# Gate steps and the inner tile of a gated FFN kept in PSUM, and a weight sum moved from GpSimd to VectorE

### What does this kernel compute?

```python
DEPTH, D_MODEL, FFN_HIDDEN = 2, 1024, 2816      # tokens: 512 of the prompt + 32 of the sample

def rmsnorm(x, g):
    return x * lax.rsqrt(jnp.mean(x * x, axis=-1, keepdims=True) + EPS) * g

def half_ffn(x, g, w_gu, w_down):
    gate, up = jnp.split(rmsnorm(x, g) @ w_gu, 2, axis=-1)
    return x + FFN_RESIDUAL * ((jax.nn.silu(gate) * up) @ w_down)

for l in range(DEPTH):
    x = half_ffn(x, ffn1_norm[l], ffn1_w_gu[l], ffn1_w_down[l])
    x = token_mix(x, ...)       # projections, three kinds of attention, output projection
    x = half_ffn(x, ffn2_norm[l], ffn2_w_gu[l], ffn2_w_down[l])
y = rmsnorm(x, final_norm)
```

### Which lines change?

The gate's two halves stay in the PSUM banks of their products. VectorE adds to them there, multiplies them by rstd there (two steps of 128x272 a pair, scale_gate), and ScalarE's SiLU reads them from there in two halves, writing one half to SBUF. The second product with rstd is taken out of the pair; the down product's result is multiplied by rstd instead (one step of 128x544 a job, 64 jobs), and a second step adds it to x. The inner tile (h) is written to PSUM and split from there in two halves. GpSimd makes S1, S2 and S4; VectorE makes S3 (third_sum, 128x512, from SBUF to SBUF). Two waits of TensorE (products 5 and 2 of pair n+2) are for the split tile of pair n instead of for the gate sums of pair n. The norm's sum, root and reciprocal come later in a phase's first cycle. The sums of tokens take the scaled copy of only half of the tiles from ScalarE and apply the gain in VectorE's own step for the others, and t_hi and t_lo of the sums 2 to 4 are made in two steps. In the opening of the kernel these steps are made for four tiles at once, from a buffer b_first, in another order.

```diff
...
+            def token_sums_b(l, which, kk, column, lap=0):
+
+                if kk >= 2:
+                    act.wait_ge(t2_made, nth(t2_made, l, t_count(which, kk - 2) + lap * KD))
+                place = up if kk % 2 else gate
+                nc.scalar.activation(place[:, :], x[:, kk, :], ACT.Copy, scale=column).then_inc(b_set, 1)
...
                 else:
+                    act.wait_ge(t2_made, nth(t2_made, l, count))
+                    nc.scalar.activation(t_hi[:, 1, kk, :], t_sum[:, 1, kk, :], ACT.Copy).then_inc(t2_hi_set, 1)
                     act.wait_ge(t4_made, nth(t4_made, l, count))
-                    nc.scalar.activation(t_hi[:, 1:4, kk, :], t_sum[:, 1:4, kk, :], ACT.Copy).then_inc(t_hi_set, 1)
+                    nc.scalar.activation(t_hi[:, 2:4, kk, :], t_sum[:, 2:4, kk, :], ACT.Copy).then_inc(t34_hi_set, 1)
...
             def silu(l, p, n, i):
-                act.wait_ge(gate_scaled, nth(gate_scaled, l, i * 2 + (pair_index(p, n) + 1)))
-                nc.scalar.activation(gate[:, :], gate[:, :], ACT.Silu).then_inc(gate_silu, 1)
+                act.wait_ge(gate_scaled, nth(gate_scaled, l, i * 4 + (2 * pair_index(p, n) + 2)))
+                if n > 0:
+                    act.wait_ge(c21_read, nth(c21_read, l, i * 2 + pair_index(p, n)))
+                nc.scalar.activation(gate[:, 0:HALF], banks[:, Z_OF[n % 2], 0:HALF], ACT.Silu)
+                nc.scalar.activation(banks[:, Y_OF[n % 2], 0:HALF], banks[:, Y_OF[n % 2], 0:HALF], ACT.Silu).then_inc(gate_silu, 1)
 
             def hidden_hi(l, p, n, i, tile):
                 act.wait_ge(h_made, nth(h_made, l, i * 2 + (pair_index(p, n) + 1)))
-                nc.scalar.activation(h_hi[:, tile, :], up_as(tile), ACT.Copy).then_inc(h_hi_set, 1)
-
-            def up_as(tile):
-                return up[:, :] if isinstance(tile, int) else up[:, :].unsqueeze(1)
+                for half, bank in ((0, Z_OF[n % 2]), (1, Y_OF[n % 2])):
+                    done = nc.scalar.activation(h_hi[:, tile, half * HALF:(half + 1) * HALF], as_tile(banks[:, bank, 0:HALF], tile), ACT.Copy)
+                done.then_inc(h_hi_set, 1)
...
-                if p % PHASES == 0:
-                    root(l, N_UP2 if p >= PHASES else N_UP1)
...
+                late = n == 0 and p % PHASES == 0
+                if late:
+                    root(l, N_UP2 if p >= PHASES else N_UP1)
+                else:
+                    silu(l, p, n, i)
...
+                if late:
+                    silu(l, p, n, i)
...
+                if m < KD // 2:
+                    nc.scalar.activation(b_first[:, m, :], x[:, m, :], ACT.Copy, scale=gain0[:, m:m + 1]).then_inc(b_set, 1)
+            act.wait_ge(t1_made, KD // 2)
+            nc.scalar.activation(t_hi[:, 0, :, :], t_sum[:, 0, :, :], ACT.Copy).then_inc(t1_hi_set, KD // 2)
             make_hi(0, first[1])
-            for j in range(KD):
-                token_sums_b(0, 0, j, gain0[:, ORDER[j]:ORDER[j] + 1])
-                token_sums_hi(0, 0, j)
-                if j in (1, 3, 5):
-                    make_hi(0, first[2 + j // 2])
+            make_hi(0, first[2])
+            act.wait_ge(t2_made, KD // 2)
+            nc.scalar.activation(t_hi[:, 1, :, :], t_sum[:, 1, :, :], ACT.Copy).then_inc(t2_hi_set, KD // 2)
+            make_hi(0, first[3])
+            make_hi(0, first[4])
+            act.wait_ge(t4_made, KD // 2)
+            nc.scalar.activation(t_hi[:, 2:4, :, :], t_sum[:, 2:4, :, :], ACT.Copy).then_inc(t34_hi_set, KD // 2)
...
-                elif role == "S4":
+                else:
                     done = nc.gpsimd.tensor_tensor(total, a12, weights(("up", p, n, "S2"))[2], ALU.subtract)
-                else:
-                    done = nc.gpsimd.tensor_tensor(total, a11, a21, ALU.subtract)
                 done.then_inc(sums_made, 1)
...
-            def scale_gate(l, p, n, i):
-                count = i * 2 + (pair_index(p, n) + 1)
-                pool.wait_ge(c12_read, nth(c12_read, l, count))
-                nc.gpsimd.tensor_tensor(gate[:, :], gate[:, :], rstd[:, :], ALU.mult).then_inc(gate_scaled, 1)
-
-            def finish_gate(l, p, n, i):
-                count = i * 2 + (pair_index(p, n) + 1)
-                pool.wait_ge(gate_silu, nth(gate_silu, l, count))
-                nc.gpsimd.tensor_tensor(gate[:, :], gate[:, :], rstd[:, :], ALU.mult).then_inc(gate_ready, 1)
-
-            def up_cycle(l, p, n, i=0):
-
-                scale_gate(l, p, n, i)
-                finish_gate(l, p, n, i)
-                if n + 2 < PAIR_N:
-                    for role in SUMS:
-                        weight_sum(l, p, n + 2, role, i)
...
-                    up_cycle(l, p, 0)
+                    for role in SUMS:
+                        weight_sum(l, p, 2, role)
                     with pool.Fori(0, LOOP_TIMES) as i:
                         for n in range(LOOP_FIRST, LOOP_FIRST + 2):
-                            up_cycle(l, p, n, i)
-                    for n in (PAIR_N - 2, PAIR_N - 1):
-                        up_cycle(l, p, n)
+                            for role in SUMS:
+                                weight_sum(l, p, n + 2, role, i)
                     if p % PHASES == 0:
                         for role in SUMS:
...
-                nc.vector.tensor_tensor(t_sum[:, 2, kk, :], up[:, upper], gate[:, upper], ALU.subtract).then_inc(t3_made, 1)
+                nc.vector.scalar_tensor_tensor(t_sum[:, 2, kk, :], other[:, upper], column, b[:, upper], ALU.mult, ALU.subtract).then_inc(t3_made, 1)
                 dve.wait_ge(t3_made, nth(t3_made, l, count))
-                nc.vector.tensor_tensor(t_sum[:, 1, kk, :], t_sum[:, 2, kk, :], gate[:, lower], ALU.add).then_inc(t2_made, 1)
+                nc.vector.tensor_tensor(t_sum[:, 1, kk, :], t_sum[:, 2, kk, :], b[:, lower], ALU.add).then_inc(t2_made, 1)
                 dve.wait_ge(t2_made, nth(t2_made, l, count))
-                nc.vector.tensor_tensor(t_sum[:, 3, kk, :], up[:, lower], t_sum[:, 1, kk, :], ALU.subtract).then_inc(t4_made, 1)
+                nc.vector.scalar_tensor_tensor(t_sum[:, 3, kk, :], other[:, lower], column, t_sum[:, 1, kk, :], ALU.mult, ALU.subtract).then_inc(t4_made, 1)
...
+                    dve.wait_ge(t4_made, nth(t4_made, l, count))
+                    dve.wait_ge(t2_hi_set, nth(t2_hi_set, l, count))
+                    sums_lo(1, kk, t2_set, 1)
+                    dve.wait_ge(t34_hi_set, nth(t34_hi_set, l, count))
+                    sums_lo(slice(2, 4), kk, t34_set, 1)
...
+            def scale_gate(l, bank, half, count):
+                dve.wait_ge(*count)
+                nc.vector.tensor_tensor(banks[:, bank, 0:HALF], banks[:, bank, 0:HALF], rstd[:, half * HALF:(half + 1) * HALF],
+                                        ALU.mult).then_inc(gate_scaled, 1)
+
+            def third_sum(l, p, n, i=0):
+
+                unit = ("up", p, n, "S3")
+                for a in ("A11", "A21"):
+                    c = chunk_of(("up", p, n, a))[0]
+                    dve.wait_ge(raw_loaded[c % RAW], l * (16 * CHUNKS // RAW) + (i * 16 + (c // RAW + 1) * 16))
+                dve.wait_ge(chunk_used, nth(chunk_used, l, i * LOOP_UNITS + FREED[unit]))
+                nc.vector.tensor_tensor(weights(unit)[2], raw_of(("up", p, n, "A11")), raw_of(("up", p, n, "A21")), ALU.subtract).then_inc(s3_made, 1)
 
             def read_c11(l, p, n, i):
-                g = pair_index(p, n)
+                g, bank = pair_index(p, n), Z_OF[n % 2]
                 dve.wait_ge(chunk_used, nth(chunk_used, l, i * LOOP_UNITS + (USED_AT[("up", p, n, "A12")] + 1)))
                 dve.wait_ge(s1_copied, nth(s1_copied, l, i * 2 + (g + 1)))
-                if n > 0:
-                    dve.wait_ge(h_made, nth(h_made, l, i * 2 + g))
-                nc.vector.tensor_tensor(gate[:, 0:HALF], banks[:, Z_OF[n % 2], 0:HALF], s1[:, :], ALU.add).then_inc(c11_read, 1)
+                nc.vector.tensor_tensor(banks[:, bank, 0:HALF], banks[:, bank, 0:HALF], s1[:, :], ALU.add).then_inc(c11_read, 1)
 
             def read_c12(l, p, n, i):
-                g = pair_index(p, n)
+                g, bank = pair_index(p, n), Y_OF[n % 2]
                 dve.wait_ge(u2_copied, nth(u2_copied, l, i * 2 + (g + 1)))
-                nc.vector.tensor_tensor(gate[:, HALF:T], banks[:, Y_OF[n % 2], 0:HALF], u2[:, :], ALU.add).then_inc(c12_read, 1)
+                nc.vector.tensor_tensor(banks[:, bank, 0:HALF], banks[:, bank, 0:HALF], u2[:, :], ALU.add).then_inc(c12_read, 1)
+
+            def scale_c11(l, p, n, i):
+                scale_gate(l, Z_OF[n % 2], 0, (c11_read, nth(c11_read, l, i * 2 + (pair_index(p, n) + 1))))
+
+            def scale_c12(l, p, n, i):
+                scale_gate(l, Y_OF[n % 2], 1, (c12_read, nth(c12_read, l, i * 2 + (pair_index(p, n) + 1))))
+
+            def norm_and_scale(l, p):
+                reciprocal_root(l, N_UP2 if p >= PHASES else N_UP1)
+                scale_c11(l, p, 0, 0)
+                scale_c12(l, p, 0, 0)
 
```

(123 more changed lines are left out.)

57 lines of the change are left out of this document (24 added, 33 removed).

### What did one profiled run look like?

How to read it: one execution, slowest core, us unless ns; L and a number is a source line. 1 busy time by engine, 2 the same in 40 slices (tenths; PEclk the granted TensorE clock), 3 DMA queues, 4 the chain that set the end, 5 groups by cost and what they waited for, 6 DMA issues and landing times.

```text
span 2356.7 us, 45782 instructions
## 1 busy us (share of the span) xinstructions
PE 2075.9 (88%) x15754; PEld 1947.1 (83%) x15754; DVE 1735.1 (74%) x2233; ACT 966.8 (41%) x1867; POOL 1124.2 (48%) x813
## 2 busy tenths in 40 slices
PE   3889989999996889988978998899999958898895
PEld 2889988997676789988968898899966858898895
DVE  7994797444756996599689749954456589939976
ACT  4442344223653543344344324422255444424443
POOL 4770574221334672376367427733043357607734
PEclk9999999999998999999999999999999979999997
DMA  2224123342000224223312322245300112332232
GB/s 102 75 89 152 64 84 130 123 156 85 10 19 28 72 74 149 81 72 124 109 56 89 128 88 84 78 152 174 106 30 10 37 35 73 118 115 72 89 129 88
DMA packets 59488, 209.21 MB, mean 89 GB/s; under 512 B 6888, under 2 KB 8808, under 8 KB 58792
## 3 DMA queue, kind: packets, MB, share of 16 engines
q1 hardware_dynamic: 52416, 188.90, 24.3%
q10 hardware_dynamic: 6900, 18.10, 2.0%
HBM read 200.15 MB, written 7.41 MB: 88 GB/s over the span
## 4 chain that ended last, share of the span: by engine, by line
PE 47%; issue 23%; DVE 15%; POOL 7%; ACT 4%; ACTq 1%; DVEq 1%; POOLq 0%
PE banks L1413 24%; PE banks L1439 20%; DVE w_lo L1076 7%; POOL gate L979 2%; ACT w_hi L637 2%; POOL probs L1051 2%; POOL gate L984 2%; DVE up L1143 2%; DVE gate L1126 1%; PE banks L1635 1%; DVE up L1134 1%; POOL uq_lo L1055 1%; DVE t_sum L1095 1%; DVE x L1375 0%; DVE t_sum L1099 0%
## 5 line engine op out<-in xcount | busy, mean ns | idle before, releaser
L1076 DVE SCALAR_TENSOR_TENSOR w_lo<-raw,w_hi 128x512 fp32r<-128x512 f32 (+2 forms) x304 | 443.3, 1462 | 137.2 <-ACT w_hi L637 137.0
L1439 PE MATMUL banks<-xg_hi,w_hi 128*128 128x272 f32 x1056 | 312.8, 296 | 76.4 <-DVE x L1375 35.9
L1439 PE MATMUL banks<-t_hi,v_hi 128*128 128x272 f32 x704 | 211.8, 301 | 116.4 <-DVE up L1134 111.9
L1439 PE MATMUL banks<-xg_lo,w_hi 128*128 128x272 f32 x1056 | 309.8, 293 | 0.0
L1439 PE MATMUL banks<-xg_hi,w_lo 128*128 128x272 f32 x1056 | 309.6, 293 | 0.0
L637 ACT ACTIVATE w_hi<-raw 128x512 fp32r<-128x512 f32 (+2 forms) x304 | 220.1, 730 | 218.0 <-PE banks L1413 179.4
L1076 DVE SCALAR_TENSOR_TENSOR w_lo<-w_sum,w_hi 128x512 fp32r<-128x512 f32 x267 | 278.7, 1070 | 5.0 <-POOL w_sum L971 5.0
L1439 PEld LDWEIGHTS banks<-xg_hi,w_hi 128*128 128x128 f32 x1056 | 203.7, 193 | 81.9 <-issue 57.1
L967 POOL TENSOR_TENSOR w_sum<-raw 128x512 f32<-128x512 f32 x89 | 149.8, 1684 | 250.4 <-PE banks L1413 185.6
L1439 PE MATMUL banks<-t_hi,w_hi 128*128 128x272 f32 x704 | 214.3, 304 | 37.6 <-DVE w_lo L1076 28.0
L1439 PEld LDWEIGHTS banks<-t_hi,v_hi 128*128 128x128 f32 x704 | 132.1, 188 | 135.3 <-DVE w_lo L1076 129.0
(11 more groups left out here) (183 smaller groups left out, 5806.9 us busy)
## 6 DMA issues: line engine op xcount, KB each, us to landing
raw<-w_stream SPq DMA_DIRECT2D x356, 512.0 KB, 3.7
mla_quv<-w_mla ACTq DMA_DIRECT2D x2, 2048.0 KB, 10.4
bias<-bias_in ACTq DMA_DIRECT2D x2, 1698.5 KB, 6.7
x<-x_in SPq DMA_DIRECT2D x4, 272.0 KB, 6.7
x<-x_in ACTq DMA_DIRECT2D x4, 272.0 KB, 6.9
av_out<-vt ACTq DMA_DIRECT2D x2, 544.0 KB, 2.7
ak_out<-ak ACTq DMA_DIRECT2D x2, 544.0 KB, 4.0
ckv_out<-ckv ACTq DMA_DIRECT2D x2, 544.0 KB, 3.2
```

The lines of the kernel that those rows point to most:

```text
L1076: nc.vector.scalar_tensor_tensor(lo, from_, 1.0, hi.bitcast(f32), ALU.mult, ALU.subtract).then_inc(lo_split, 1)
L1439: done = mm(banks[:, bank, 0:HALF], w[:, wk], v[k], start=fresh and k == 0 and step == 0, stop=k == KD // 2 - 1 and step == 2, skip_group_ ...
```

### What were the times without the change?

| | before |
|---|---|
| median of 3 runs | 2361.09 us (2360.29 to 2363.8) |
| profiled execution: time / span | 2358.47 us / 2356.7 us |
| TensorE matmul busy (PE) | 2075.9 us, 88% |
| VectorE busy (DVE) | 1735.1 us, 74% |
| GpSimd busy (POOL) | 1124.2 us, 48% |
| ScalarE busy (ACT) | 966.8 us, 41% |
| busy tenths of DVE, first ten slices of 40 | 7 9 9 4 7 9 7 4 4 4 |
| busy tenths of POOL, the same slices | 4 7 7 0 5 7 4 2 2 1 |
| chain that ended last | PE 47%, issue 23%, DVE 15%, POOL 7%, ACT 4% |

### Faster or slower?

The edit saved 6.2% of the run time.

| | before | after |
|---|---|---|
| median | 2360.69 us (2357.57 to 2363.8, 4 runs) | 2216.22 us (2212.04 to 2217.64, 4 runs) |
| ratio to before, 95% interval | | 0.9385 (0.9367 to 0.9403) |
| span of the profiled execution | 2356.7 us | 2215.7 us |
| PE / DVE / ACT / POOL busy | 88 / 74 / 41 / 48% | 92 / 71 / 43 / 30% |

A forecast was written before the change was run, and what follows sets the result against it. VectorE, slowed by GpSimd, was taken to bound the up pairs: 9.3 + 1.8 = 11.1 us a pair after the change, saving 1.3 us in about 80 pairs, so 2361 - 104 = 2257 us, range 2222 to 2300 us.

The forecast's parts named there:

- VectorE's own work: In an up pair after the change: eight SBUF steps of 0.68 us and nine PSUM steps of 0.43 us, 9.3 us.
- The wait that was to be had: In up pairs: 12.4 us a pair against 10.4 us at the down stretch's pace, so 2 us a pair.
- The blocking that stays: In an up pair: three GpSimd steps remain, 3.6 us, about half beside PSUM steps or step ends, adding 1.8 us.
- The number of pairs: Over all up stretches: 1.3 us saved in each of about 80 pairs, 104 us.
- The longer step after the last down job and the opening: Outside up pairs: an added VectorE step costs about 1 us, four times; reordered opening and split token sums give it back.
- The way to the other side: In up pairs: new waits and full 3.6 us of blocking, 12.9 us a pair, about 2400 us; slower given chance 0.06.
- The rival: In up pairs, from the follow-ups: gate-step latency on GpSimd held TensorE; three idle steps would leave 2216 us; no chance given.

### Why was the prediction right in its direction and wrong in its size?

The forecast was 2257 us (2222 to 2300); the kernel took 2216.22 us. That VectorE bounded the up pairs, that GpSimd's steps made it slow, and that this would be worth over 100 us was right. The main cause of the measured gain: a VectorE step with two inputs in SBUF does not run beside a GpSimd step that reads SBUF, and the change took three of six such GpSimd steps out of each pair and two of VectorE's steps out of their reach. Blocking fell from 6.0 to 1.5 us a pair and the cycle from 12.63 to 10.57 us, although VectorE's own work rose from 6.6 to 8.3 us. Put to the test, three GpSimd steps a pair whose results nobody used, added to the changed kernel in 64 cycles, took it from 2216 to 2408 us; three that only wrote to SBUF left it at 2212.7 us.

The step of the prediction that failed is VectorE's own work in a pair: it was put at 9.3 us and measures 8.3 us. With it VectorE stayed the bound at 11.1 us a pair, and only 1.3 of the 2 us were forecast; in truth VectorE fell below TensorE's 10.5 us, and all of them came.

Point by point:

- **The wait that was to be had.** The prediction put 2 us a pair between VectorE's pace and TensorE's (12.4 and 10.4 us, from the matmuls in 40 us). The cycles measure 12.63 and 10.57 us, so the 2 us were right, and all of them were won: TensorE is busy 40.00 of 40 us.
- **VectorE's own work, mis-sized.** It was added up as eight SBUF steps at 0.68 and nine PSUM steps at 0.43 us, 9.3 us. In a row they start every 0.60 and 0.35 us, and the own work measures 8.3 us. The listed time of one step is not what it costs the next.
- **The blocking that stays.** It was put at 1.8 us, half of three steps of 1.2 us; the trace has 1.5 us.
- **The floor.** 8.3 + 1.5 = 9.8 us is below TensorE's 10.5 us, so TensorE sets the cycle. With 8.3 us and the forecast's own 1.8 us it would have been so too.
- **The number of pairs, a second error that hid part of the first.** The gain a pair was counted 80 times. Before, 72 distances of cycles had the full 12.64 us; 68 of them shrank to 10.6 us, and four, where the norm's factor now comes late in a phase's first cycle, grew to 15.5 to 16.1 us. All of the 2 us in 80 pairs would have given 2361 - 160 = 2201 us, below the range; the kernel stopped at 2216 us. What the late norm costs by itself no run shows.
- **Which steps meet.** That half of a GpSimd step's time blocks was a guess that came out nearly right here and is no rule. With the inner tile put back in SBUF, the same three GpSimd steps blocked 3.0 us a pair in place of 1.5, and the kernel took 2256.9 us, 43 us more by the ratios to the kernel before.
- **The parts.** Moving the weight sum S3 alone to VectorE, in the kernel before, gave 41 us (2361.75 to 2320.62 us). Putting it back on GpSimd in the changed kernel cost 35 us (2251.92 us), where I had expected none, so the rest of the change, without S3, is worth 110 us.
- **Outside of the up pairs.** The longer step after the last down job and the opening were to cancel out. The stages other than up pairs grew by 5 us together. With the opening alone in its old order the kernel took 2219.2 us, 3 us more, which the intervals don't separate.
- **The way to the other side** (the full 3.6 us of blocking, and new waits because the gate's banks are held longer) did not come: TensorE's new waits are 6.7 us in all, in four first cycles.

The rival, that the two gate steps on GpSimd delayed TensorE by their latency in the chain from gate to hidden tile, does not explain the gain: the S3 sum is not on that chain and its move alone gave 41 us, and the added steps that are on no chain took back more than the gain. That the shorter chain gives a few us of its own is not excluded.

### What carries over to other kernels?

Where VectorE is busy all the time, look at which rows of its timeline have grown, step by step, over the shortest row of the same form, and at what GpSimd does at that moment: work that GpSimd takes over can cost VectorE as much as doing it itself (a GpSimd step here cost up to 1.1 us, the same sum 0.60 us on VectorE). An operand of a VectorE step in PSUM takes that step out of GpSimd's way, as does a GpSimd step that reads nothing; but the other steps shift with it, so look at the new order too. Cost a run of steps by the distance of their starts, compare the sum with the next engine's floor before setting a range, and count the cycles that really have the full length.

### What did the runs show of the hardware that was not expected?

- The cost of a GpSimd step to VectorE is not one number: 0.28 to 0.84 us a step in the changed kernel, 0.9 to 1.1 us when the inner tile lay in SBUF, 1.1 us for the fourth step when the sum S3 was put back on GpSimd. It depends on which VectorE step it meets. An order in which PSUM steps stand beside GpSimd's should save time with no work moved; no run tried it.
- A GpSimd step is slowed as well: the weight sum S3 took 1.76 us where it came while a split of VectorE was still running, and the sum S1 (also two blocks of raw weights) 1.32 us where it began while VectorE stood idle.
- With three more reading GpSimd steps a cycle the granted clock was 0.91 and 0.96 in two neighbouring stretches of up pairs. TensorE waited for VectorE's sum 147.3 us in 72 waits there, 2.0 us a wait. In the kernel before, with 111.9 us in 80 waits, 1.4 us a wait, it stayed at 1.00 in such stretches. That the longer waits lower it was not tested.
